# Dense attention tiles placed ahead of the scan's features, and two heads' masks in one operation

## What was changed

The six "b" tiles are made before the features of part 0 and not beside its scan (`AHEAD`), and their four weight blocks come first in the ring. The order of the rest is "ai", "c"; the places of the high parts and the points where blocks are split follow. The ratio of scan steps to tiles becomes 12 to 10 in part 0 and stays 9 to 11 in part 1. GpSimd copies the dense kind's context queries before it clears the scan's buffers. The masks of two heads (two adjacent banks) are copied in one operation of 128 x 2 x (512 or 256), in both parts and layers.

```diff
@@ list_weights
         for t in range(2):
+            if t == 0:
+                rows(("b", l), w, C_B, 512)
             for name, c in (("q", C_AQ), ("f", C_FF), ("b", C_FB)):
                 cols(("hg", l, t, name), w, c + P * t)
             if t == 0:
                 rows(("ai", l), w, C_AI, 256, 4)
-                rows(("b", l), w, C_B, 512)
                 rows(("c", l), w, C_C, 512)
@@
-            return [(tag, m) for tag in (("ai", "b", "c") if t == 0 else ("cv", "d")) for m in range(TT)]
+            return [(tag, m) for tag in (("b", "ai", "c") if t == 0 else ("cv", "d")) for m in range(TT)]
...
-        HI_PLACES = (("free", "o", "v0", "v1", "q0", "q1", "free", "o", "v0", "v1", "q0", "q1", "v0"),
+        HI_PLACES = (("free", "o", "v0", "v1", "q0", "q1", "free", "o", "v0", "v1", "q0", "q1", "free"),
                      ("free", "q0", "q1", "s0", "s1", "s2", "free", "s0", "s1"))
-        SPLIT_BEFORE = ({1: (6,), 2: (7,), 3: (8,), 6: (9, 10), 12: (11, 12)}, {1: (5,), 2: (6,), 6: (7, 8)})
-        SPLIT_WITH = (5, 4)
+        SPLIT_BEFORE = ({0: (1, 2, 3), 1: (4,), 2: (5,), 7: (9,), 8: (10,), 9: (11,), 10: (12,)}, {1: (5,), 2: (6,), 6: (7, 8)})
+        SPLIT_WITH = ({1: (6,), 2: (7,), 3: (8,)}, {0: (1,), 1: (2,), 2: (3,), 3: (4,)})
+
+        AHEAD = (TT, 0)
+        PACE = ((12, 2 * TT - 2), (9, 2 * TT - 1))
@@ layer, on TensorE, ScalarE and VectorE
                 for t in range(2):
+                    beside = stream(l, t)
+                    for _ in range(AHEAD[t]):
+                        next(beside)
                     scan_inputs(l, t)
-                    beside = stream(l, t)
                     next(beside)
                     next(beside)
-                    alongside(scan(l, t), 14 if t == 0 else 9, beside, 18 if t == 0 else 11)
+                    alongside(scan(l, t), PACE[t][0], beside, PACE[t][1])
@@ scan, on VectorE
-                    for g in range(scan_groups(l) if level < FIRST_STATE else 0):
+                    for g in range(0, scan_groups(l) if level < FIRST_STATE else 0, 2):
                         lo_tile, hi_tile = group_tiles(g)
-                        n = hi_tile - lo_tile
-                        dve.wait_ge(*scan_mm.at("level", l, t, level, g))
+                        n, b = hi_tile - lo_tile, banks["level", level, g]
+                        dve.wait_ge(*scan_mm.at("level", l, t, level, g + 1))
...
-                        dve.copy_predicated(att[:, g % 2, lo_tile:hi_tile, :], bc(level_mask[:, level, :], 1, [P, n, P]),
-                                            bank(banks["level", level, g])[:, 0:n * P].rearrange("p (j n) -> p j n", n=P)).then_inc(scan_dve(("level", l, t, level, g)), 1)
+                        mask = level_mask[:, level, :].unsqueeze(1).unsqueeze(1).to_broadcast([P, 2, n, P])
+                        dve.copy_predicated(att[:, :, lo_tile:hi_tile, :], mask,
+                                            psum[:, b:b + 2, 0:n * P].rearrange("p h (j n) -> p h j n", n=P)).then_inc(scan_dve(("level", l, t, level, g, g + 1)), 1)
```

More of the change, by code:

```diff
@@ L491, in stream_tiles @@
         def stream_tiles(t):
-            return [(tag, m) for tag in (("ai", "b", "c") if t == 0 else ("cv", "d")) for m in range(TT)]
+            return [(tag, m) for tag in (("b", "ai", "c") if t == 0 else ("cv", "d")) for m in range(TT)]
         def input_blocks(l, t):
-            names = (("ai", 2), ("b", 4), ("c", 4)) if t == 0 else (("cv", 2), ("d", 4))
-            return [("hg", l, t, name) for name in "qfb"] + [(name, l, i) for name, n in names for i in range(n)]
-        HI_PLACES = (("free", "o", "v0", "v1", "q0", "q1", "free", "o", "v0", "v1", "q0", "q1", "v0"),
+            features = [("hg", l, t, name) for name in "qfb"]
+            if t == 0:
+                return [("b", l, i) for i in range(4)] + features + [("ai", l, i) for i in range(2)] + [("c", l, i) for i in range(4)]
+            return features + [("cv", l, i) for i in range(2)] + [("d", l, i) for i in range(4)]
+        HI_PLACES = (("free", "o", "v0", "v1", "q0", "q1", "free", "o", "v0", "v1", "q0", "q1", "free"),
                      ("free", "q0", "q1", "s0", "s1", "s2", "free", "s0", "s1"))
-        SPLIT_BEFORE = ({1: (6,), 2: (7,), 3: (8,), 6: (9, 10), 12: (11, 12)}, {1: (5,), 2: (6,), 6: (7, 8)})
-        SPLIT_WITH = (5, 4)
+        SPLIT_BEFORE = ({0: (1, 2, 3), 1: (4,), 2: (5,), 7: (9,), 8: (10,), 9: (11,), 10: (12,)}, {1: (5,), 2: (6,), 6: (7, 8)})
+        SPLIT_WITH = ({1: (6,), 2: (7,), 3: (8,)}, {0: (1,), 1: (2,), 2: (3,), 3: (4,)})
+        AHEAD = (TT, 0)
+        PACE = ((12, 2 * TT - 2), (9, 2 * TT - 1))
         def block_before(l, t, j):
@@ L839, in scan @@
                     pe.wait_ge(*scan_dve.at("e", l, t, level))
-                    level_mm(level, E[:, 1], E[:, 0], lambda g: scan_dve.at("level", l, t, level, g))
+                    level_mm(level, E[:, 1], E[:, 0], lambda g: scan_dve.at("level", l, t, level, g - g % 2, g - g % 2 + 1))
                     yield True
@@ L859, in scan @@
                 yield True
-                pe.wait_ge(*scan_dve.at("level", l, t, FIRST_STATE - 1, scan_groups(l) - 1))
+                pe.wait_ge(*scan_dve.at("level", l, t, FIRST_STATE - 1, scan_groups(l) - 2, scan_groups(l) - 1))
                 pe.wait_ge(*scan_act.at("state", l, t, "context"))
@@ L1311, in scan_inputs @@
                 for n, (name, s, t0, t1) in enumerate(hg_tiles(l)):
-                    if n < SPLIT_WITH[t]:
-                        split_input(l, t, n + 1)
+                    for j in SPLIT_WITH[t].get(n, ()):
+                        split_input(l, t, j)
                     act.wait_ge(*mm_done.at("hg", l, t, name, s))
@@ L1383, in scan @@
                 if t == 0:
-                    act.wait_ge(*mm_done.at("weights", ring.number("b", l, 2)))
+                    act.wait_ge(*mm_done.at("weights", ring.number("ai", l, 0)))
                 for j in range(last_q_of(l)):
@@ L1842, in scan @@
                         decays(level + 1)
-                    for g in range(scan_groups(l) if level < FIRST_STATE else 0):
+                    for g in range(0, scan_groups(l) if level < FIRST_STATE else 0, 2):
                         lo_tile, hi_tile = group_tiles(g)
-                        n = hi_tile - lo_tile
-                        dve.wait_ge(*scan_mm.at("level", l, t, level, g))
+                        n, b = hi_tile - lo_tile, banks["level", level, g]
+                        dve.wait_ge(*scan_mm.at("level", l, t, level, g + 1))
                         if level == 0:
-                            dve.wait_ge(*scan_act.at("base", l, t, g))
+                            dve.wait_ge(*scan_act.at("base", l, t, g + 1))
                         else:
-                            dve.wait_ge(*scan_dve.at("level", l, t, level - 1, g))
-                        dve.copy_predicated(att[:, g % 2, lo_tile:hi_tile, :], bc(level_mask[:, level, :], 1, [P, n, P]),
-                                            bank(banks["level", level, g])[:, 0:n * P].rearrange("p (j n) -> p j n", n=P)).then_inc(scan_dve(("level", l, t, level, g)), 1)
+                            dve.wait_ge(*scan_dve.at("level", l, t, level - 1, g, g + 1))
+                        mask = level_mask[:, level, :].unsqueeze(1).unsqueeze(1).to_broadcast([P, 2, n, P])
+                        dve.copy_predicated(att[:, :, lo_tile:hi_tile, :], mask,
+                                            psum[:, b:b + 2, 0:n * P].rearrange("p h (j n) -> p h j n", n=P)).then_inc(scan_dve(("level", l, t, level, g, g + 1)), 1)
                     yield True
@@ L2432, in load_block_2, with copy_queries @@
                 load(cmp_valid, a["c_cmp_valid"], block2_loaded, ("all",))
+            def copy_queries(l, tiles):
+                for tag, m in tiles:
+                    if tag in HEADS and LT <= m < last_q_of(l):
+                        nq = HEADS[tag][0] * HEADS[tag][2]
+                        q_dst = {"b": q_b, "c": q_c, "d": q_d}[tag][:, m, :]
+                        pool.wait_ge(*rows_act.at("raw", tag, l, m))
+                        pool.wait_ge(*keys_ready(tag, l, m))
+                        pool.tensor_copy(placed(tag, q_dst), in_groups(raw[raw_turn(l, tag, m) % 2][:, 0:nq])).then_inc(rows_pool(("q", tag, l, m)), 1)
             def layer(l):
@@ L2441, in layer @@
                 for t in range(2):
+                    tiles = stream_tiles(t)
+                    copy_queries(l, tiles[0:AHEAD[t]])
                     pool.wait_ge(*scan_act.at("ln", l, t))
@@ L2444, in layer @@
                     pool.memset(states, 0.0).then_inc(scan_pool(("states", l, t)), 1)
[L2445 to L2451, removed]
+                    copy_queries(l, tiles[AHEAD[t]:])
                     stage_wait(2 + 4 * l + t)
```

## The computation

```python
h = x * (1.0 + scale[:, None]) + shift[:, None]
(a_q, a_i, a_ff, a_fb, b_q, b_k, b_v, c_q, c_k, c_v, d_q, d_k, d_v, g_lat) = jnp.split(h @ w_in, SPLIT_AT, axis=-1)
...
y_a, yc_a = hgrn2_mixer(a_q, a_i, a_ff, a_fb, ...)        # the scan
qB = apply_rope(rms_norm(split_heads(b_q, GA_HEADS), ga_qn), rope64)
kB = apply_rope(rms_norm(split_heads(b_k, GA_KV), ga_kn), rope64)
vB = split_heads(b_v, GA_KV)
kBc = rms_norm(split_heads(b_kc, GA_KV), ga_kn)
...
qC, kC, vC = diff_qk(c_q, n, True), diff_qk(c_k, n, True), split_heads(c_v, DF_HEADS)   # rope, no norm
qD = apply_rope(split_heads(d_q, WN_HEADS), rope64)                                     # rope, no norm
```

## Baseline

| | |
|---|---|
| median of 3 runs (lowest to highest) | 2372.48 us (2372.2 to 2372.6) |
| the profiled execution: time, span | 2378.82 us, 2377.0 us |
| busy over the span: PE, PEld, DVE, ACT | 85%, 60%, 52%, 33% |
| mean granted clock of PE | 0.923 |
| chain of waits by engine: PE, DVE, ACT | 67%, 20%, 6% |
| masks (DVE, L1851) in part 0 of layer 0, mean of 128x512, of 128x256 | 718 ns, 434 ns (84 in the whole run) |
| layer 0: lambda rows land, on the chain | 68.01 + 6.34 us |
| layer 1: logarithm of part 0, of part 1 start | 856.99, 1024.56 us |
| layer 1: last output products of part 0, of part 1 start (0.95 us each) | 993.17, 1117.85 us |

### Its profile

How to read it: one execution, slowest core, us unless ns; L and a number is a source line. 1 busy time by engine, 2 the same in 40 slices (tenths; PEclk the granted TensorE clock), 3 DMA queues, 4 the chain that set the end, 5 groups by cost and what they waited for, 6 DMA issues and landing times.

```text
span 2377.0 us, 27355 instructions
## 1 busy us (share of the span) xinstructions
PE 2030.4 (85%) x10304; PEld 1436.9 (60%) x10304; DVE 1231.1 (52%) x2754; ACT 782.0 (33%) x1668; POOL 57.5 (2%) x98
## 2 busy tenths in 40 slices
PE   4777987999789586887998859977989997999999
PEld 1766864545444275775555424545578885887887
DVE  2386275645555748355655454883644443433333
ACT  3322333544431242333554211112543323323222
POOL 1100000000000100000000200000000000000000
PEclk8889998999899888898999978997899998999999
DMA  7201201010461311111010431112023332333331
GB/s 266 33 18 36 63 19 36 1 36 10 135 246 54 68 36 36 45 36 36 1 36 1 131 85 51 55 45 54 1 85 95 95 99 61 89 98 98 96 95 66
DMA packets 149025, 157.33 MB, mean 66 GB/s; under 512 B 5596, under 2 KB 110208, under 8 KB 148896
## 3 DMA queue, kind: packets, MB, share of 16 engines
q1 hardware_dynamic: 142464, 135.81, 18.8%
q0 software_dynamic: 6432, 19.78, 3.0%
HBM read 151.37 MB, written 4.19 MB: 65 GB/s over the span
## 4 chain that ended last, share of the span: by engine, by line
PE 67%; DVE 20%; ACT 6%; issue 3%; DMA 2%; POOL 1%; DVEq 0%; ACTq 0%; SPq 0%; POOLq 0%
PE psum L1172 10%; PE psum L1173 10%; PE psum L1174 10%; PE psum L744 6%; PE psum L773 5%; PE psum L939 5%; PE psum L1070 4%; PE psum L972 3%; PE psum L953 3%; PE psum L707 2%; DVE stats L1967 2%; PE psum L760 2%; PE psum L761 2%; PE psum L762 2%; ACT arena L1458 1%
## 5 line engine op out<-in xcount | busy, mean ns | idle before, releaser
L1172 PE MATMUL psum<-part,part 128*128 128x512 f32 (+1 forms) x1072 | 417.0, 389 | 51.2 <-DVEq L1739 23.2
L1173 PE MATMUL psum<-part,part 128*128 128x512 f32 (+1 forms) x1072 | 414.9, 387 | 0.0
L1174 PE MATMUL psum<-part,part 128*128 128x512 f32 (+1 forms) x1072 | 414.1, 386 | 0.0
L1269 ACT ACTIVATE arena<-psum 128x384 f32<-128x384 f32 (+7 forms) x435 | 170.9, 406 | 570.1 <-PE psum L707 228.9
L2302 DVE TENSOR_TENSOR part<-arena,part 128x1024 fp32r<-128x1024 f32 x112 | 137.3, 1226 | 251.5 <-ACT part L1269 251.5
L1172 PEld LDWEIGHTS psum<-part,part 128*128 128x128 f32 x1072 | 205.5, 192 | 94.4 <-issue 30.3
L1269 ACT ACTIVATE part<-arena 128x1024 fp32r<-128x1024 f32 (+1 forms) x212 | 193.2, 939 | 205.7 <-PE psum L1174 140.9
L744 PE MATMUL psum<-arena 128*128 128x512 f32 (+2 forms) x576 | 227.0, 553 | 8.9 <-ACT arena L1269 4.6
L1174 PEld LDWEIGHTS psum<-part,part 128*128 128x128 f32 x1072 | 205.4, 192 | 40.7
L1173 PEld LDWEIGHTS psum<-part,part 128*128 128x128 f32 x1072 | 205.8, 192 | 39.7
L1967 DVE TENSOR_REDUCE stats<-psum 128x1 f32<-128x768 f32 (+6 forms) x208 | 138.8, 709 | 157.5 <-PE psum L939 156.1
(11 more groups left out here) (272 smaller groups left out, 2460.9 us busy)
## 6 DMA issues: line engine op xcount, KB each, us to landing
arena<-in_w_in SPq DMA_DIRECT2D x80, 512.0 KB, 4.1
arena<-in_w_mlp SPq DMA_DIRECT2D x64, 512.0 KB, 3.8
arena<-in_w_ada SPq DMA_DIRECT2D x48, 512.0 KB, 5.7
arena<-in_w_gate SPq DMA_DIRECT2D x32, 512.0 KB, 4.0
arena<-in_w_out SPq DMA_DIRECT2D x24, 512.0 KB, 3.7
arena<-in_w_branch SPq DMA_DIRECT2D x8, 512.0 KB, 3.7
arena<-in_x POOLq DMA_DIRECT2D x4, 512.0 KB, 9.2
arena<-in_x POOLq DMA_DIRECT2D x1, 2048.0 KB, 8.7
```

Source lines behind the costliest of these rows:

```text
L1172: pe.matmul(dst, lo, x_hi_, start=first, stop=False)
L1173: pe.matmul(dst, hi, x_lo_, start=False, stop=False)
L1174: return pe.matmul(dst, hi, x_hi_, start=False, stop=last)
L1269: return act.activation(dst, src, ACT.Copy)
```

## Forecast, written ahead of the run

VectorE was taken to bound the scan while dense tiles ran beside it (busy 56.0 of 61 us). Gains of 6 us in layer 0, 6 in layer 1 and 3 for masks sum to 15: 2358 us, between 2346 and 2373.

## On the chip

New time over old: 0.9955, so close to no change.

| | before | changed |
|---|---|---|
| median (lowest to highest), 5 runs each | 2372.2 us (2370.4 to 2372.6) | 2361.4 us (2354.6 to 2363.8) |
| ratio, 95% interval | | 0.9955 (0.9942 to 0.9967) |
| the profiled execution: time, span | 2378.82, 2377.0 us | 2356.19, 2354.3 us |
| busy PE, DVE | 2030.4, 1231.1 us | 2017.1, 1228.2 us |

The change is worth 10.8 us by the medians. Their stages say where time went, but exaggerate the sum; a trace of the old tile order nearer to its median comes with the first experiment.

What follows compares the result with a forecast made beforehand.

Steps and rivals of the forecast that it cites:

- 3 us for the masks: Scan masks: 42 operations fewer at some 150 ns fixed cost save 6.3 us of VectorE, about half on the path.
- 49 and 43 us less: Scan, part 0: without its dense tiles it approaches part 1, 49 us less in layer 0, 42.9 in layer 1.
- 2 us on top for the differential kind's wider tiles: Scan, part 0: the differential kind's tiles are wider than part 1's, costing 2 us a layer.
- 35 us for the dense tiles ahead of the features: Ahead of the features: four tiles of 6.4 us VectorE, five weight splits of 1.24, about 3 us stall.
- a stall of 3: Ahead of the features: TensorE stalls about 3 us, as VectorE still has two context tiles when query features want their bank.
- 6 us in layer 0 for query products: Layer 0, ahead of the features: query products no longer hide under the late lambda rows, costing 6 us.
- the 41 in the sum: Layer 0, ahead of the logarithm: 35 us for the dense tiles and 6 us for the query products.
- 35 in the sum: Layer 1, ahead of the logarithm: 35 us for the dense tiles, nothing for the wait for lambda.
- The strongest way to be slower: Dense stretch is VectorE's alone, 50 us instead of 35, earlier overlap lost: 2385 us; slower had chance 0.12.

Runs made afterwards that it cites:

- the first experiment: The kernel before with only the two-head joint masks added, tiles and weights in their old order: 2372.4 us against 2373.0, ratio 1.0005.

## Looking back

### Why the prediction was right, and which terms were off

The forecast was 2358 us, between 2346 and 2373, and faster. The time was 2361.4 us, 10.8 below before; the forecast gain was 15. The direction and the mechanism came out as forecast. That the sum came so near is partly luck. Against a trace of the old tile order with joined masks, taken near its median, the scan became shorter by 9 us more than forecast in the two layers together, the stretch ahead of the logarithm grew by 5 us more, and the 3 us for the masks were not there.

**The cause.** The change pays because it takes the head norms of the dense attention tiles out of VectorE's way between the levels of the scan. With these norms left out, and nothing else altered, the old order (these tiles beside the scan) fell from 2373.0 to 2322.4 us, the new one (these tiles ahead of the features) only from 2361.4 to 2346.3 (the first from one session, the second from two). Norms thus cost 51 us in the old order and about 15 in the new: 36 us saved. Within the old order's first scan part of layer 0 their absence was worth 24.9 us: 18 of waits of TensorE, 7 of busy time at a granted clock of 0.97 instead of 0.90. Without norms the new order is 24 us the slower: its scans were 25.7 and 22.6 us shorter in the two layers, and the stretches ahead of the logarithm 39.3 and 31.9 us longer, 23 us in sum. That is the net cost of making six tiles a layer outside the scan. The 36 us less these 24 are the measured gain by construction (the four times are the same), so the difference is no check of the account. The evidence is that the sign turned, and that the stages moved with it.

**The scan's first part loses the dense tiles and comes down to the length of the second part ("part 1"), 49 and 43 us less: right, and more than that.** The time from the logarithm that opens the first part ("part 0") to its last output products fell by 53.4 us in layer 0 and 48.2 in layer 1 between the two traces; against a trace of the old tile order that lay nearer its median, by 51.1 and 46.1. The forecast had 47 and 41, for it put 2 us on top for the differential kind's wider tiles. The new part 0 took 100.2 and 88.9 us where part 1 of the same run took 104.4 and 94.0, so that in place of 2 us more there were 4 to 5 us less. Why the two parts differ so was not isolated.

**35 us for the dense tiles ahead of the features (four tiles of VectorE work, five weight splits, a stall of 3): low by about 4.** From the first split of weights to the first feature product lie 37.2 us in layer 0 (76.53 to 113.69) and 37.0 in layer 1, not the 32 that were forecast beside the stall. The stall was there, but of 1.6 us instead of 3: the forward gate's products waited for VectorE's query multiplication behind the last dense tile. TensorE's first feature product, and the first after the stall:

```profile
113.69 0.47 PE L1180 MATMUL psum<-part,part 128*128 128x512 f32 x1
...
123.87 0.47 PE L1180 MATMUL psum<-part,part 128*128 128x512 f32 x1 [1.62 <-DVE arena L1815]
```

One tile's head work was 6.46 us (85.06 to 91.52), as forecast (6.4), and with a weight split in between the first tiles came 7.6 us apart (L1888 is the first operation of a tile's head work, in the chain of waits of the changed kernel):

```profile
85.06 0.57 DVE arena_tmp L1888
...
92.66 0.56 DVE arena_tmp L1888
...
100.25 0.56 DVE arena_tmp L1888
```

What was low is the time to the first of them: 8.5 us from the first split at 76.53, with TensorE at a clock of 0.58 from 76 to 84 us. Nor is VectorE alone the limit. Leaving the norms out, about 4.7 us of VectorE a tile, shortened the stretch to the logarithm by 2.9 us in layer 0 and 8.1 in layer 1 only. TensorE was busy 28.3 of 29 us between 84 and 113 us with the norms, and all of the 24 us from 84 to 108 without them. The forecast priced this stretch by VectorE's operations alone; TensorE's own work was close behind.

**6 us in layer 0 for query products that no longer run while the rows of lambda (the differential kind's parameters) are awaited: not borne out as a difference between the orders.** The logarithm did come 42.1 us later, near the 41 in the sum. Of these, 37.2 are the tiles and 1.6 the stall, so that by this trace some 3 us are left for the lost head start instead of 6. And with lambda's work moved into the scan, the old order took 2346.5 us and the new one 2335.5: the same 11 us apart as with the wait. The new order was then still held, for 7.3 us in layer 0, by the gains in the same queue, so a head start lost and a wait kept could not be told apart further. Layer 1 has the same wait, of which the forecast said nothing; its logarithm came 39.3 us later after the last split of rows than before, against 35 in the sum.

**3 us for the joint masks (one operation for two heads): wrong.** In the old tile order the joint masks alone gave a ratio of 1.0005 (0.9994 to 1.0016). The step that failed was to take the fixed part of an operation's duration (2 x 434 less 718, 150 ns) for time in which the engine is held, and to put half of it on the path. Masks in a row overlap: four with durations of 2.30 us in sum took 1.98 from first start to last end, the two joint ones 1.89. The Trainium skill, "Perfetto Trace Analysis", section "Optimizing Scalar/DVE Operations", says that the write acknowledgement in a profiled latency overlaps with the next instruction, and that grouping can help a saturated engine. By the first sentence the trace agrees; the gain of grouping was 0.09 us of 1.98 here.

**The strongest way to be slower** was 50 us for the dense stretch instead of 35, with 2385 us (15 us more in each of two layers would have been 2388). The stretch was 37 us plus the stall, so that it did not come about. Only without the norms did the new order turn out slower, by 24 us.

### What to carry to other kernels

Two large amounts that cancel for the most part can hide in a reordering, here 102 us saved and 81 us added in the traces. Price the work where it stood by what it delayed there, and where it goes by both engines, since a stretch that one engine paces by a small margin is shortened little by relieving it. A quick test of which work matters is to leave it out under both orders: if the gap changes sign, that work carries more than the whole gain. Durations of like operations in a row are not to be added; read the first start and the last end before an operation is merged away.

### What the runs showed of the hardware

A granted clock is part of the price of an idle wait. In the changed kernel TensorE did six operations in the 14 us of layer 0's wait for the rows of lambda, at 0.50, and the following 8 us, with 17 operations, were granted 0.58, before 1.00 came. With products to do in that time, as in the changed order with the work for lambda moved into the scan (busy 13.3 of 15 us at 0.75), the 8 us from 76 to 84 ran at 1.00, with 37 operations. The windows of that run:

```profile
61.00:76.00 15.00, 13.32 (x47) 10.73 (x48) 6.38 (x9) 4.64 (x7) 5.27 (x10) 0.75 0.55 23
76.00:84.00 8.00, 8.00 (x37) 6.59 (x36) 7.35 (x25) 2.43 (x6) 0.00 (x0) 1.00 0.01 2
```

How much of the 26 us between the two kernels (2361.4 and 2335.5, in two sessions) is the clock's was not measured.
